# Second attention: scores and values steps issued two by two in place of one by one

## The diff under test

In the second attention (`s.br == 1`) values steps are put into the plan only when the number of the step, i, is odd. At an odd i the loop then puts in all that are due, which is two. So the order becomes: two scores steps, two values steps, of steps i - 5 and i - 4. Fillers still go in ahead of the first values step of their unit. The first attention keeps its order.

```diff
         plan.append(("S", s))
         if ended:
             plan.append(("div", ended.pop(0)))
-        while done <= i - LOOK[queue[done].br]:
+        while (i % 2 or s.br == 0) and done <= i - LOOK[queue[done].br]:
             values_step(queue[done])
             done += 1
         if 0 < i and queue[i - 1].kind == "band":
```

## The computation

```python
def swa_latent(q, k, v, ck, cv, sink):
    ...
    k_band, v_band = band(k), band(v)            # 3 blocks of 128 keys around each block of queries
    mask = (np.abs(kj - BLOCK - qi)[None] <= SWA_WINDOW) & (key_pos >= 0) & (key_pos < n)
    band_logits = jnp.einsum('bnqkgd,bnjkd->bkgnqj', qb, k_band).astype(jnp.float32) * scale
    band_logits = jnp.where(mask, band_logits, NEG_INF)
    ctx_logits = jnp.einsum('bnqkgd,blkd->bkgnql', qb, ck).astype(jnp.float32) * scale
    ...
    p = softmax_f32(jnp.concatenate([band_logits, ctx_logits, sink_col], axis=-1))
    out = (jnp.einsum('bkgnqj,bnjkd->bnqkgd', p_band, v_band)
           + jnp.einsum('bkgnql,blkd->bnqkgd', p_ctx, cv))
    return out.reshape(b, n, SWA_HEADS * HEAD_DIM)
```

## The kernel as it stood

| | |
|---|---|
| time, median of 3 runs | 1868.4 us (1867.58 to 1869.3) |
| the profiled execution | 1869.46 us, span of its slowest core 1867.9 us |
| busy, whole span: TensorE, VectorE, ScalarE, GpSimd | 95%, 63%, 34%, 14% |
| scores of the second attention | 865.8 to 985.6 us of the span |
| granted TensorE clock between 860 and 1040 us | 1.00 |

### One profiled run, no edit

How to read it: one execution, slowest core, us unless ns; L and a number is a source line. 1 busy time by engine, 2 the same in 40 slices (tenths; PEclk the granted TensorE clock), 3 DMA queues, 4 the chain that set the end, 5 groups by cost and what they waited for, 6 DMA issues and landing times.

```text
span 1867.9 us, 30628 instructions; the slowest of 8 cores (1861.5 to 1867.9 us)
## 1 busy us (share of the span) xinstructions
PE 1772.5 (95%) x9948; PEld 812.9 (44%) x10123; DVE 1180.4 (63%) x1683; ACT 636.0 (34%) x937; POOL 260.5 (14%) x259
## 2 busy tenths in 40 slices
PE   1999999999999999999999999999999999999996
PEld 0434444444444344445434444444444444444442
DVE  1456666666667945667784444467766666666688
ACT  3461111111114655777994222254411111111144
POOL 2000000000002300226661000031100000000043
PEclk9999999999999999999999999999999999999998
DMA  9934323334111634541215111341031111011114
GB/s 199 237 61 68 68 45 70 57 57 79 35 35 46 163 97 96 90 101 49 78 58 124 34 18 35 84 120 45 1 68 34 35 23 31 15 35 35 35 46 180
DMA packets 22647, 130.27 MB, mean 70 GB/s; under 512 B 2656, under 2 KB 4448, under 8 KB 13024
## 3 DMA queue, kind: packets, MB, share of 16 engines
q0 software_dynamic: 14112, 83.02, 24.5%
q1 hardware_dynamic: 8384, 45.29, 6.7%
HBM read 178.67 MB, written 23.59 MB: 108 GB/s over the span
## 4 chain that ended last, share of the span: by engine, by line
PE 84%; DVE 4%; DMA 4%; issue 4%; ACT 3%; POOL 1%; DVEq 0%; ACTq 0%; POOLq 0%
PE ps L666 38%; PE ps L619 20%; PE ps L684 19%; PE ps L819 4%; PE ps L774 2%; DMA adas<-w_ada 2%; DMA bias<-bias 1%; DVE tmpn L1050 1%; ACT hT L912 1%; DMA wslot<-f1w 1%; PE ps L652 1%; DVE xT L1044 1%; DVE xT L1073 1%; DVE actb L1062 1%; PE ps L636 1%
## 5 line engine op out<-in xcount | busy, mean ns | idle before, releaser
L666 PE MATMUL ps<-hT,wslot 128*128 128x512 bf16 x3458 | 826.9, 380 | 8.1 <-ACT hT L912 4.7
L1073 DVE SCALAR_TENSOR_TENSOR xT<-ps,scal,xT 128x512 f32<-128x512 f32 x848 | 597.7, 744 | 199.4 <-PE ps L684 196.2
L666 PEld LDWEIGHTS ps<-hT,wslot 128*128 128x128 bf16 x3520 | 345.3, 98 | 425.2 <-issue 14.3
L684 PE MATMUL ps<-actb,wslot 128*128 128x512 bf16 x1716 | 448.6, 381 | 12.4 <-DVE xT L1073 4.1
L922 ACT ACTIVATE sgb<-ps 128x512 f32<-128x512 f32 x220 | 131.3, 597 | 809.4 <-PE ps L666 809.1
L684 PEld LDWEIGHTS ps<-actb,wslot 128*128 128x128 bf16 x1760 | 169.4, 98 | 221.5 <-issue 25.6
L1062 DVE TENSOR_TENSOR actb<-ps,sgb 128x512 bf16<-128x512 f32 x220 | 152.0, 691 | 165.1 <-PE ps L666 161.5
L619 PE MATMUL ps<-hT,w_g 128*128 128x512 bf16 x624 | 143.5, 379 | 0.9 <-issue 0.2
L1161 DVE TENSOR_TENSOR tmpn<-ps,tmpn 128x512 f32<-128x512 f32 x80 | 55.2, 692 | 120.1 <-PE ps L619 116.5
L912 ACT ACTIVATE hT<-tmpn,scal 128x512 bf16<-128x512 f32 x120 | 82.1, 716 | 69.3 <-DVE tmpn L1050 52.1
L1050 DVE SCALAR_TENSOR_TENSOR tmpn<-xT,scal,rstd 128x512 f32<-128x512 f32 x120 | 94.2, 814 | 15.7 <-ACT rstd L904 14.2
(11 more groups left out here) (122 smaller groups left out, 1245.9 us busy)
## 6 DMA issues: line engine op xcount, KB each, us to landing
adas<-w_ada POOLq DMA_DIRECT2D x17, 1024.0 KB, 10.1
wslot<-f1w POOLq DMA_DIRECT2D x11, 1024.0 KB, 9.3
wslot<-f2w POOLq DMA_DIRECT2D x11, 1024.0 KB, 8.0
scrX<-xT SPq DMA_DIRECT2D x5, 2048.0 KB, 7.8
xT<-scrX SPq DMA_DIRECT2D x5, 2048.0 KB, 13.5
xT<-x_fm POOLq DMA_DIRECT2D x8, 1024.0 KB, 42.2
y_fm<-xT SPq DMA_DIRECT2D x8, 1024.0 KB, 4.0
csT<-c_cs SPq DMA_DIRECT2D x15, 512.0 KB, 3.5
```

Source lines behind the costliest of these rows:

```text
L666: mm = e.matmul(banks[u.b], wv[:, c, j * 128:(j + 1) * 128], hT[:, c, tsl(t)], start=(c == 0), stop=(c == 7))
L684: mm = e.matmul(banks[u.b], wdv[:, j, dc * 128:(dc + 1) * 128], act_in[:, j, :], start=(g1 == groups[0] and j == 0), stop=(g1 == g and j = ...
L1073: e.scalar_tensor_tensor(xT[:, HOME[t], dc, :], banks[u.b], scal[:, ph, 2, dc, kind(t):kind(t) + 1], xT[:, HOME[t], dc, :], ALU.mult, ALU. ...
```

## Timing with the edit

Slower: a run takes 1.1% more time than it did.

| | before | after |
|---|---|---|
| time, median | 1868.4 us | 1892.7 us |
| ratio, 95% interval | | 1.0114 (1.0082 to 1.0146) |
| span of the slowest core | 1867.9 us | 1888.4 us |
| ScalarE idle for scores, second attention | 6.4 us | 28.9 us |
| 22 steps (one head pair) take | 28.65 us | 34.26 us |

A forecast was written before the change was run, and what follows sets the result against it. TensorE was taken to set the pace in the second attention, ScalarE close behind and limiting the gain to its idle time. 6.4 us regained and 2.2 us lost made about 4.2 us net: 1864.2 us, range 1860.0 to 1869.0.

The forecast's parts named there:

- Each change between scores and values products costs TensorE 0.11 us: Second attention, TensorE: each change between the two kinds costs about 0.11 us; pairing halves changes, about 10 us over 88 steps.
- TensorE sets the pace, ScalarE is close behind: Second attention: in a typical 20 us TensorE is busy 19.14 us and ScalarE 18.52 us; VectorE, at 16.13, has more slack.
- Most of the 6.4 us that ScalarE waits for scores comes back: Second attention: ScalarE's 6.4 us of waiting for scores is mostly regained, little of its 4.0 us for evicted sums.
- A projection inside or ahead of a pair leaves ScalarE idle 0.3 us: Second attention: ScalarE, with two or three score tiles stored, idles 0.3 us in half of fifteen units, 2.2 us lost.
- The strongest way to the other side: Second attention: with three score buffers, bursts delay scores and values steps, 0.2 us for each of 20 units; about 1872 us.

## Looking back

### Why the prediction was wrong

The change, which issues the scores and the values products of the second attention two by two, was forecast to gain 4.2 us (1864.2 us). It cost 1.1%: the ratio is 1.0114 (1.0082 to 1.0146), 1892.7 us against 1868.4.

**The main cause** is the eight places where the last values step of a unit and the first of the next fall into one pair. The first values step overwrites the unit's sums, so it waits for their eviction, and behind it on TensorE's queue stand the next scores, which ScalarE needs. With the pairing kept only at those eight places and the rest one by one, the kernel was still 1.00% slower (1887.1 us); with the pairing kept everywhere but at those eight, it was 0.25% slower (1873.9 us). With the change ScalarE idled 1.9 to 3.2 us at each of the eight, 22.4 us together, and 28.9 us in all for scores, against 6.4 us before. The Trainium skill, "TensorE: Matmul & The Clock Gate", section "The mechanism", says that matmuls start and end strictly in program order; the trace agrees: in the trace of after, scores at 953.45 us start only behind the values product that had waited 1.39 us for the eviction.

About half of that cost is VectorE's order: the paired plan puts a mask of up to 1.8 us ahead of the eviction. With that mask behind the eviction at the eight places, the pairing at those places alone cost 0.51% in place of 1.00%. The rest is that no scores step stands between the two values steps: in that run TensorE no longer waited for the eviction at seven of the eight places, yet ScalarE still idled 1.3 to 2.0 us at each of them. And with the unit's first values step moved behind the next scores step, and all other pairs kept, the loss fell from 1.14% to 0.54%, and 22 steps took 30.46 us in place of 34.26 (28.65 before). The two parts overlap: a scores step in between also hides a part of the eviction.

Point by point:

- *Each change between scores and values products costs TensorE 0.11 us, and pairs halve them, 0.115 us a step.* Right in size. In after a pair of scores steps and a pair of values steps take 0.54 us (953.45 to 953.99) and 1.00 us (953.99 to 954.99), 1.54 us together; before, two of each took 2 x 0.87 = 1.74 us. That is 0.10 us a step, as forecast. The Trainium skill, "TensorEngine Tiling (Array Packing)", section "Key Properties", says that a change of the tiling mode drains TensorE. The scores use 64 rows of the array and the values products 64 columns; that each change costs 0.11 us is in keeping with it, though no run here shows what the 0.11 us are made of.
- *TensorE sets the pace, ScalarE is close behind.* Right, but closer than the prediction used. Before, TensorE never waited for a score tile, and ScalarE idled only 1.6 us of each 28.65 us (0.27, 0.92, 0.22 and 0.19), so 27 us of every 28.65 are ScalarE's own work, and the 2 us or so that pairs save on TensorE in 22 steps could bring 1.6 us at most. With the pairs everywhere but at the eight places, the 22 steps took 29.89 us: 1.2 us more, not less. 0.7 us of it are idle time of ScalarE (2.3 us in place of 1.6) and 0.2 us busy time (26.76 in place of 26.57); the cause of this small loss stays open.
- *Most of the 6.4 us that ScalarE waits for scores comes back.* Wrong on its own account. The waits grew by 22.5 us, about the whole loss; and with the pairs kept everywhere but at the eight places they were 8.7 us, so nothing came back there either. 4.9 of the 6.4 us lay at the start of the stage, before 888 us, and only 1.5 us in the steady stretch. Two of these early gaps, in before:

```profile
868.91 1.87 ACT L951 ACTIVATE sqb<-ps 128x768 bf16<-128x768 f32 x2 [1.53 <-PE ps L774]
...
874.37 1.02 ACT L951 ACTIVATE sqb<-ps 128x1024 bf16<-128x1024 f32 x1 [1.75 <-PE ps L774]
```

- *A projection inside or ahead of a pair leaves ScalarE idle 0.3 us in about half of the fifteen units, 2.2 us in all.* This is the step that turned the sign: the 2.2 us were 22.4 us. ScalarE did run dry at such pairs, but for about 3 us where a pair holds the end of one unit and the start of the next; at the other pairs of the steady stretch its gaps ahead of an exponential were 0.40 us. The sum counted the projection, one or two values steps and one scores step against two or three exponentials in store. It left out the eviction (1.21 us), the mask ahead of it (1.76 us), and that the 1.35 us of reciprocal work now stand behind the next scores.
- *The strongest way to the other side: bursts against three score tiles.* Not the main cause. TensorE did wait 12.3 us ahead of scores for tiles, but with the eight pairs split and the rest kept this fell to 2.3 us, and with those eight alone it was 2.7 us while nearly the whole loss was there. Bursts may be a part of the 0.25% that the other pairs cost; no run separates them out.

The clock had a small part. On the slowest core of after TensorE was granted 1.2 GHz for about ten microseconds at the end of the stage; five other cores had a drop there too, and one of them three more earlier in the stage:

```profile
1000.00:1002.00 2.00, 1.74 (x12) 0.65 (x12) 0.70 (x2) 0.07 (x2) 0.00 (x0) 0.50 0.04 8
...
1008.00:1010.00 2.00, 1.67 (x14) 1.06 (x12) 0.75 (x1) 0.50 (x1) 1.29 (x2) 0.52 0.00 0
```

From the end of the last scores to the first product of the merge there were 7.2 us in place of 4.1, so the clock can account for at most about 3 us of the difference of this core; one more values step behind the last scores is in this too.

### What to carry to other kernels

Before steps are paired on an in-order engine, look where a pair straddles the reuse of an accumulator: the second of the two waits for an eviction, and whatever feeds the other engines waits behind it. Keep the producer of the next engine's work between the last use and the first reuse, and put the eviction ahead of other work on the engine that does it. And take the room for a gain from the idle time of the second-busiest engine over one whole period of the steady state: here it was 1.6 us in 28.65, and most of the idle time that the prediction counted on lay at the start of the stage.

### What the runs showed of the hardware

The granted clock of TensorE was 1.00 all through the second attention on all cores of before; on the slowest core TensorE was busy 16.9 to 19.6 us of each 20. With the masks moved and all pairs kept, at 15.4 to 17.1 us of 20 from 886 to 986 us, every core had three or four drops to 1.2 GHz, and a projection of 1.9 us took 3.5 us in one; the waits of TensorE just ahead of that drop were 0.85, 0.52 and 0.41 us. The slowest core of after had no drop up to 998 us at 14.3 to 16.3 us of 20, so the busy share of such a stretch does not tell the two apart. With the eight pairs alone and the mask behind the eviction, six of eight cores had no drop at all and two had one. So in the run with the masks moved and all pairs kept, a shorter wait for the eviction (4.7 us in place of 10.1) came together with a lower clock, and the stage did not get shorter; why the clock fell there more often than in after was not shown.
